# Spare identity products in TensorE's waits before attentions and expert gates

**Profile.** One profiled execution on the slowest core, in us unless ns is written; L12 is line 12 of the kernel. 1 busy time (PEld: TensorE's weight loads), 2 busy tenths in 40 slices (PEclk: granted clock), 3 DMA queues, 4 the chain that ended last, 5 costly groups with the idle time before them and its releaser, 6 DMA issues.

```text
span 3368.3 us, 61004 instructions
## 1 busy us (share of the span) xinstructions
PE 3227.7 (96%) x19488; PEld 2836.9 (84%) x19488; DVE 2310.6 (69%) x4737; ACT 1874.4 (56%) x3496; POOL 411.5 (12%) x518
## 2 busy tenths in 40 slices
PE   7899999999989999999999989999999999899999
PEld 7689987898978898889888878888779888778887
DVE  4656655665888754674888896666745888896665
ACT  4554445444634535555666695555655666785554
POOL 0200020000000000000333340000001333330000
PEclk9899999999999999999999999999989999999999
DMA  6145552555546452435555505555525555406554
GB/s 226 63 150 184 185 183 101 182 187 177 166 133 204 146 190 94 161 132 181 189 191 187 189 11 176 193 193 193 174 96 183 188 188 191 137 32 206 193 193 149
DMA packets 149255, 547.13 MB, mean 162 GB/s; under 512 B 16650, under 2 KB 16698, under 8 KB 148608
## 3 DMA queue, kind: packets, MB, share of 16 engines
q1 hardware_dynamic: 143136, 521.21, 46.5%
q0 software_dynamic: 5984, 24.08, 2.0%
HBM read 542.01 MB, written 3.20 MB: 162 GB/s over the span
## 4 chain that ended last, share of the span: by engine, by line
PE 64%; issue 20%; DVE 7%; ACT 4%; POOL 4%; POOLq 0%; DMA 0%; ACTq 0%; DVEq 0%
PE bank L549 17%; PE bank L551 17%; PE bank L550 17%; POOL parts L3953 4%; PE bank L4008 3%; DVE ring_low L481 2%; PE bank L1268 2%; PE bank L2238 1%; PE bank L631 1%; ACT ring_high L475 1%; PE bank L1416 1%; ACT first_hot_gated L4089 1%; DVE acc L2310 1%; PE bank L1405 1%; PE bank L2439 1%
## 5 line engine op out<-in xcount | busy, mean ns | idle before, releaser
L481 DVE TENSOR_TENSOR ring_low<-ring,ring_high 128x1024 fp32r<-128x1024 f32 x943 | 1144.5, 1222 | 464.2 <-ACT ring_high L475 460.2
L475 ACT ACTIVATE ring_high<-ring 128x1024 fp32r<-128x1024 f32 x943 | 980.8, 1051 | 105.7 <-PE bank L551 84.2
L3988 PE MATMUL bank<-h_feat,ring_high 128*128 128x512 f32 x2048 | 710.2, 394 | 0.0
L549 PE MATMUL bank<-h_feat,ring_high 128*128 128x256 f32 x1984 | 573.8, 289 | 19.8 <-DVE ring_low L481 15.0
L3989 PE MATMUL bank<-h_feat,ring_low 128*128 128x256 f32 x2048 | 567.6, 277 | 0.0
L550 PE MATMUL bank<-h_feat,ring_low 128*128 128x256 f32 x1984 | 566.7, 286 | 0.0
L551 PE MATMUL bank<-h_feat,ring_high 128*128 128x256 f32 x1984 | 566.6, 286 | 0.0
L549 PE MATMUL bank<-ring_low,hid_high 128*128 128x512 f32 x1280 | 499.4, 390 | 5.2 <-DVE hid_low L4237 3.6
L551 PE MATMUL bank<-ring_high,hid_high 128*128 128x512 f32 x1280 | 499.3, 390 | 0.0
L550 PE MATMUL bank<-ring_high,hid_low 128*128 128x512 f32 x1280 | 499.1, 390 | 0.0
L3988 PEld LDWEIGHTS bank<-h_feat,ring_high 128*128 128x128 f32 x2048 | 384.0, 188 | 89.1
(11 more groups left out here) (560 smaller groups left out, 4221.9 us busy)
## 6 DMA issues: line engine op xcount, KB each, us to landing
ring<-stream SPq DMA_DIRECT2D x994, 512.0 KB, 3.3
row<-rows POOLq DMA_DIRECT2D x15, 512.0 KB, 5.3
bias_c<-bias_by_distance POOLq DMA_DIRECT2D x1, 3072.0 KB, 19.9
x_kept<-x_tok POOLq DMA_DIRECT2D x2, 1024.0 KB, 5.4
x_tok<-x_kept POOLq DMA_DIRECT2D x2, 1024.0 KB, 6.1
bias_a<-bias_by_distance POOLq DMA_DIRECT2D x1, 1536.0 KB, 15.3
x_tok<-x POOLq DMA_DIRECT2D x1, 1024.0 KB, 5.6
mem<-mem POOLq DMA_DIRECT2D x1, 1024.0 KB, 10.0
```

The lines of the kernel that those rows point to most:

```text
L475: A.activation(self.high[:, g % HIGH, :], self.ring[:, g % RING, :], ACT.Copy).then_inc(self.rounded, 1)
L481: V.tensor_tensor(self.low[:, g % RING, :], self.ring[:, g % RING, :], self.high[:, g % HIGH, :].bitcast(F32), ALU.subtract).then_inc(self ...
L549: T.matmul(out, lh, rl, start=start, stop=False, **kw)
L3988: T.matmul(out[:, :], wh[:, at], c.ht_both[:, :, n, :], start=n == 0, stop=False, skip_group_check=True)
```

**Timings so far.**

| | before |
|---|---|
| median of 3 runs | 3385.97 us (3385.77 to 3389.99) |
| the profiled execution's own time | 3370.12 us |
| its span | 3368.3 us |
| mean granted clock of TensorE | 0.982 |
| TensorE busy | 3227.7 us (96%), 19488 matmuls |
| VectorE busy | 2310.6 us (69%) |
| ScalarE busy | 1874.4 us (56%) |
| GpSimd busy | 411.5 us (12%) |

**Task.**

```python
def causal_attention(q, k, v, scale):            # one of the attentions; the others are alike
    s = jnp.einsum('bhqd,bhkd->bhqk', qi, k).astype(jnp.float32) * scale
    s = jnp.where(k_pos[None, :] <= q_pos[:, None], s, -jnp.inf)
    p = jax.nn.softmax(s, axis=-1).astype(v.dtype)
    return jnp.einsum('bhqk,bhkd->bhqd', p, v)

def peer_ffn(x, ...):                            # 16384 experts, 16 picked by each of 8 heads
    idx = ...                                    # the two keys of each picked expert
    g = jax.nn.softmax(top_s.astype(jnp.float32), axis=-1)
    u = jnp.take(expert_down, idx, axis=0)
    act = jax.nn.gelu(jnp.einsum('btd,bthkd->bthk', xi, u).astype(jnp.float32))
    v_sel = jnp.take(expert_up, idx, axis=0)
    return jnp.einsum('bthk,bthkd->btd', (g * act).astype(xi.dtype), v_sel)
```

**Patch.** A helper `spare` issues n products of the identity with itself into one PSUM bank; nothing reads what it writes, and the next products overwrite it. It is called with five products before the first turn of every attention, with ten before the first score of the last attention, and in each expert layer with 14 before the turn of the keys and eight before the first gate product. To put them behind the wait that frees the bank and ahead of the wait for the operands, the two waits change places at these spots.

```diff
+    def spare(self, T, bank, n):
+        for _ in range(n):
+            T.matmul(self.ps[bank][:, 0:P], self.ident[:, :], self.ident[:, :], start=True, stop=True)
...
+    TURN, VALUE, TAKE, FIRST = 2, 3, 4, 5
...
     def pe_scores(self, T, u, scores):
-        if u == 0:
-            for w in self.ready:
-                T.wait_ge(*w)
         if u >= 3:
             T.wait_ge(*self.taken(u - 3))
         elif self.before[u]:
             T.wait_ge(*self.before[u])
+        if u == 0:
+            self.c.spare(T, 0, self.spare)
+            for w in self.ready:
+                T.wait_ge(*w)
...
     def pe_turn(self, T, u):
         heads, v = self.heads, self.turn_of(u)
-        T.wait_ge(*self.inverse.at(u))
         if v >= 2:
             T.wait_ge(*self.copied.at(v - 2))
         elif self.before[3 + v]:
             T.wait_ge(*self.before[3 + v])
+        if v == 0:
+            self.c.spare(T, 3, self.FIRST)
+        T.wait_ge(*self.inverse.at(u))
...
-        self.attn = Attention(c, 8, self.heads, ready=[self.w_qkv[2].out.end(), self.t_k.end()],
+        self.attn = Attention(c, 8, self.heads, ready=[self.w_qkv[2].out.end(), self.t_k.end()], spare=10,
...
+        c.spare(T, 4, 14)
         self.t_keys.pe(T, self.gates.end())
 
         def product(b, i=None):
-            T.wait_ge(*nth(self.hot2_made, b, i, BANKS))
-            T.wait_ge(*nth(self.hot_gated, b, i, BANKS))
             if i is not None:
                 T.wait_ge(*nth(self.times, b - BANKS, i, BANKS))
             elif self.before_product[b]:
                 T.wait_ge(*self.before_product[b])
+            if i is None and b == 0:
+                c.spare(T, 0, 8)
+            T.wait_ge(*nth(self.hot2_made, b, i, BANKS))
+            T.wait_ge(*nth(self.hot_gated, b, i, BANKS))
```

More of the change, by code:

```diff
@@ L1171, with __init__ @@
 class Attention:
-    TURN, VALUE, TAKE = 2, 3, 4
-    def __init__(self, c, units, heads, ready=(), bias=False, mask=None, per=1, mix=False, gate=None):
+    TURN, VALUE, TAKE, FIRST = 2, 3, 4, 5
+    def __init__(self, c, units, heads, ready=(), bias=False, mask=None, per=1, mix=False, gate=None, spare=0):
+        self.spare = spare
         self.c, self.units, self.heads, self.ready = c, units, heads, ready
```

**Estimate beforehand.** The prediction took TensorE, at its granted clock, to set the pace in the last attention's low stretch (2452.9 to 2470.0 us). Its terms, 6.5 + 1.4 + 1 - 1, made about 8 us less: 3378 us, from 3371 to 3387.

**Effect.** Faster: a run takes 0.55% less time than it did.

| | before | after |
|---|---|---|
| median | 3385.97 us | 3365.85 us |
| range of 5 runs | 3382.96 to 3389.99 us | 3364.09 to 3373.69 us |
| the profiled execution's own time | 3370.12 us | 3364.09 us |
| its span | 3368.3 us | 3362.3 us |
| mean granted clock | 0.982 | 0.992 |

The medians are 20.1 us apart. The ratio of the runs is 0.9945 (18.6 us), with a 95% interval of 0.9933 to 0.9958. The two profiles differ by only 6.0 us in span, so the profile of before must be read with care. These are lines of the page of after (its first two parts, and the two products of the expert down loop; columns: busy us, mean ns of one, idle before).

What follows compares the result with a forecast made beforehand.

Steps and rivals of the forecast that it cites:

- the first turns, put at zero: First turns of the attentions: no gain forecast for the five spares, apart from 1 us in the second attention.
- an earlier recovery of the clock: Second attention: the clock comes back to its full level sooner, which may give 1 us.
- The last attention: Ten spares before its first score hold the clock; 17.1 us become about 8.6, net gain 6.5 us.
- The 2 us taken off for a wait before the first turn: Last attention: once scores are quick, a wait opens before the first turn, costing about 2 of 8.5 us saved.
- The expert layers: Fourteen spares at the expert keys: if the clock holds, 0.7 us gained in each of two layers, 1.4 in all.
- The exposed spares: Attentions whose first turn has nothing to wait for: five spares cost up to 0.7 us each, about 1 in all.
- The way to the other side: Leftover idle still drops the clock, first-turn spares add 1 to 4 us: about 3388 us; chance of slower 0.08.

**Why the prediction was wrong.**

**The main cause.** The kernel became 20.1 us faster (3385.97 to 3365.85 us) because TensorE spends less time at 1.2 GHz. The spares are products of the identity that nothing reads, put into TensorE's waits. The mean granted clock of a profiled execution with the same changed order of waits but no spares was 0.981 over 3387.6 us, and with all spares 0.992 over 3362.3 us. It is not a matter of one trace: over the timed executions the clock was 0.980 to 0.983 before the change, 0.980 to 0.985 without spares, 0.986 to 0.988 with the spares before the first turns alone, and 0.989 to 0.992 with all. (The 3368.3 us span of the page of before was of an execution with quicker expert down loops, 22.19 us a pass of eight tiles where the profiled executions of all other kernels had 22.61; that is no effect of the change.) Of the gain, the five spares before each attention's first turn (the first products that transpose and scale its softmax weights) brought 10 us alone (0.30%), the ten before the last attention's first score 6 us alone (0.18%), those of the expert layers none that could be measured (ratio 1.0000), and the changed order of the waits none (1.0003). The parts add to 0.48%, within the whole's interval of 0.42 to 0.67% around 0.55%.

**The step that failed: the first turns, put at zero.** The prediction, 3378 us, gave the second attention 1 us for an earlier recovery of the clock and took 1 us off for spares in attentions without a wait; it had no term for the others. Alone these spares made the kernel 10 us faster. Two things were wrong. In the attentions at 484 and 578 us a wait of 1.7 to 2.1 us behind short scores was followed by a low stretch, in which TensorE ran back to back. The six records of one turn at 484 us took 1.65 us there, and 0.94 us with the spares in front. The two places are worth 2.8 and 3.3 us when traces are compared. The only rows that the prediction gave for such a wait, 1.72 us long, came from an attention where the clock had stayed up. The other thing is the size of the recovery in the second attention. Its clock was low already when the wait before the first turn (2.70 us) began; with five spares in that wait the low stretch was 6.8 us instead of 17.1, and a short one right behind it was gone, together worth 6.0 us and not 1. With the spares in these three attentions alone the kernel was 7.5 us faster, and with the spares in the other four it was level (1.0003).

**The last attention: 6.5 us forecast, 6.1 measured alone (interval 2.4 to 9.5).** The mechanism was right: ten spares in the wait of 3.5 us before the first score save most of the low clock behind it. That the size came out so near is partly luck, for three terms were off. The low stretch was taken to shrink by half; with these spares alone there was none, and the trace gained 8.8 us in this attention. The 2 us taken off for a wait before the first turn were not lost: no such wait opened. And the spares cost more than forecast. A spare is a float32 product and two records in the trace; the prediction took the duration of one record, 0.14 us, so ten were put at 1.4 us. They took 2.50 us at the full clock and 4.11 us at the low one. They were also taken to start at the head of the wait, but stood 1.92 us behind ScalarE's copy of their bank. So they ran past the wait, by 0.7 us alone and by 2.3 us in the whole change. The clock was worth that: in the whole change the 17.1 us of low clock shrank to 3.4.

**The expert layers: 1.4 us forecast, nothing measured.** The 14 spares ahead of the turn of the keys filled 3.29 us of the wait of 5.2, not 1.9, and held the clock at 1.00 where it had been 0.67. The forecast that this is worth little was right: with these spares alone 10.2 us of low clock went in the first layer and 6.8 of 10.2 in the second, and the trace gained only 1.9 and 1.2 us there, since the gates' products wait for ScalarE. The trace with these spares alone lost as much in two falls of the clock further on, 1.6 us each. That the spares brought those about is not shown: one of the two stands also in traces without spares in the expert layers. A gain of 3 us would lie inside the interval (0.9989 to 1.0012).

**The exposed spares: right in kind.** The prediction took off up to 0.7 us for each attention whose first turn has nothing to wait for. With only the first-turn spares the trace loses 1.1 us in the attention at 1290 us. In the last one the five ran at the low clock and cost 2.1 us, which a shorter low stretch behind them gave back.

**The way to the other side** (the idle that is left beside the spares drops the clock all the same, and the kernel is slower) came about only in part: in the last attention the clock had fallen by the time the spares ran, but it was back with the first score. The whole was outside the range, 3371 to 3387 us, by 5 us, and the first turns' 10 us are what it lacked.

**How far lost clock is lost time.** From the mean clocks, the profiled execution without spares gave up 3387.6 x 0.019 = 64 us of full speed and that of the whole change 3362.3 x 0.008 = 27 us. The difference is 37 us; the spans differ by 25.3 us. What is left can lie in spares that stand in no wait and in low stretches in which TensorE waited or another engine set the pace. The Trainium skill, in the page "TensorE: Matmul & The Clock Gate", section "Terms", puts the penalty of a throttled stretch at its length times the missing share of the clock; by that rule the gain would be those 37 us. The measurement, 25.3 us between the same two executions, decides: here the rule gives an upper bound.

**What to carry to other kernels.**

Look at the granted clock behind every wait of TensorE, also those of 2 us that follow short products: where TensorE runs back to back at half clock behind one, some products in the wait are nearly free and can give back two to three times their own time (2.8 us for 1.38, and 8.8 for 2.50, here). Put them only where the wait is longer than they are, count a float32 product twice, and make sure that their own bank is free at the wait's head. Where another engine sets the pace, a held clock is worth next to nothing. Price each place by itself, and the total by timed runs only: executions of the kernel before ran from 3373.68 to 3389.66 us on one chip, and the clock fell in one trace where it stayed up in another.

**What the runs showed of the hardware that was not expected.**

- Low stretches did not end at once when work came back. In the last attention of before TensorE was busy without a gap from 2451.5 us, the clock fell at 2452.9 us and stayed at half until 2470 us, 17.1 us later. With all spares the low stretch was 3.4 us, and with those before the last attention's first score alone there was none.
- Which waits are hit varies from kernel to kernel, also where the instructions are the same: in the first cross attention the clock fell when three others had spares (0.66 for 1.00) and in no other trace, and at about 2395 us it fell in four traces and not in the other four. Why a given wait is hit was not settled.
- The expert down loop, at a granted clock of 1.00, has two speeds for the same instructions: 22.19 us a pass in the profiled execution of before and 22.61 us in those of all seven other kernels, 13.6 us over the kernel. What sets it was not tried; it means that one profiled execution's span (3368.3 us) can lie well below the kernel's usual time (median 3385.97 us).
